# Earlier decay loads, exchanged PSUM banks and a later filter step in a Hyena and attention block on 8 cores

**Profile.** How to read it: one execution, slowest core, us unless ns; L and a number is a source line. 1 busy time by engine, 2 the same in 40 slices (tenths; PEclk the granted TensorE clock), 3 DMA queues, 4 the chain that set the end, 5 groups by cost and what they waited for, 6 DMA issues and landing times. The chain is left out here.

```text
span 823.8 us, 13772 instructions; the slowest of 8 cores (813.8 to 823.8 us)
## 1 busy us (share of the span) xinstructions
PE 708.1 (86%) x5782; PEld 567.8 (69%) x5782; DVE 439.3 (53%) x506; ACT 304.9 (37%) x375; POOL 139.3 (17%) x201
## 2 busy tenths in 40 slices
PE   2779999999999989999768989978989998765666
PEld 2559898899999889888654666746556565524445
DVE  3944267553643998626543432445566656451573
ACT  4822223132353555415432344333434344302141
POOL 4030000000000000000000440345353634111000
PEclk9569999999999999999985799999999999986688
DMA  8750230232443345617875234366777667752160
GB/s 217 237 161 26 80 100 30 99 105 93 141 157 107 103 154 159 199 53 229 255 173 188 81 104 102 103 181 184 173 199 182 187 167 185 233 142 69 63 219 25
DMA packets 66591, 116.68 MB, mean 142 GB/s; under 512 B 5698, under 2 KB 39714, under 8 KB 66402
## 3 DMA queue, kind: packets, MB, share of 16 engines
q1 hardware_dynamic: 57730, 90.59, 37.5%
q0 software_dynamic: 8800, 25.22, 10.8%
HBM read 77.51 MB, written 6.82 MB: 102 GB/s over the span
## 5 line engine op out<-in xcount | busy, mean ns | idle before, releaser
L122 DVE TENSOR_TENSOR win_split<-win_raw,win_split 128x2048 fp32r<-128x2048 f32 x40 | 91.4, 2290 | 51.0 <-ACT win_split L118 51.0
L118 ACT ACTIVATE win_split<-win_raw 128x2048 fp32r<-128x2048 f32 x40 | 76.3, 1911 | 43.4 <-PE psum L626 23.9
L1453 DVE TENSOR_TENSOR products<-psum,spectra 128x1024 f32<-128x1024 f32 x48 | 58.5, 1218 | 53.9 <-PE psum L1233 53.8
L344 PE MATMUL psum<-xa_high,win_split 128*128 128x512 f32 x192 | 78.2, 407 | 2.9 <-PEq L157 2.9
L1074 POOL TENSOR_TENSOR filter_folded<-filter_taps 128x512 f32<-128x512 f32 x48 | 60.7, 1286 | 74.2 <-DVE filter_taps L1431 43.7
L602 PE MATMUL psum<-xe_high,win_split 128*128 128x128 f32 (+2 forms) x320 | 59.4, 282 | 3.5 <-DVE win_split L122 3.5
L626 PE MATMUL psum<-win_split,xe_high 128*128 128x512 f32 x144 | 48.1, 412 | 11.1 <-DVE win_split L122 11.1
L346 PE MATMUL psum<-xa_high,win_split 128*128 128x256 f32 x192 | 54.2, 282 | 0.0
L348 PE MATMUL psum<-xb_high,win_split 128*128 128x256 f32 x192 | 54.2, 282 | 0.0
L396 ACT ACTIVATE z_pad<-psum,cols_in 128x1024 f32<-128x1024 f32 (+1 forms) x18 | 16.9, 936 | 98.8 <-PE psum L348 84.5
L602 PEld LDWEIGHTS psum<-xe_high,win_split 128*128 128x128 f32 x320 | 50.4, 192 | 4.3 <-DVE win_split L122 4.1
(11 more groups left out here) (212 smaller groups left out, 1625.9 us busy)
## 6 DMA issues: line engine op xcount, KB each, us to landing
win_raw<-in_w_in SPq DMA_DIRECT2D x40, 1024.0 KB, 6.4
decay_chunk<-in_decay SPq DMA_DIRECT2D x24, 256.0 KB, 9.4
filter_mid<-stage_filter SPq DMA_DIRECT2D x24, 256.0 KB, 4.8
filter_mid<-stage_filter POOLq DMA_DIRECT2D x24, 256.0 KB, 4.5
x_tok<-in_x_nat SPq DMA_DIRECT2D x8, 512.0 KB, 9.4
wout_raw<-in_w_out SPq DMA_DIRECT2D x4, 1024.0 KB, 14.1
v_tok_d<-z_tok POOLq DMA_DIRECT2D x6, 512.0 KB, 3.2
x_tok_d<-z_tok POOLq DMA_DIRECT2D x6, 512.0 KB, 3.3
```

Source lines behind the costliest of these rows:

```text
L118: act.activation(self.slot(u)[:, 0, :], self.raw[u % self.n_raw][:], ACT.Copy).then_inc(self.high_done, 1)
L122: dve.tensor_tensor(self.slot(u)[:, 1, :], self.raw[u % self.n_raw][:], self.slot(u)[:, 0, :].bitcast(F32), ALU.subtract).then_inc(self.lo ...
L344: pe.matmul(ps[:, 2 * (n % 2), :], w, xa[xp][:, k, 0:512], start=begin, stop=end)
L1453: dve.tensor_tensor(prod.rearrange("p (x k) n -> p x k n", x=2), ps[:, 4 + g % 2, :].rearrange("p (x n) -> p x n", x=2).unsqueeze(2).to_br ...
```

**Timings so far.**

- time, median of 3 runs: 826.76 us (824.44 to 830.25)
- the profiled execution: 825.55 us, span of its slowest core 823.8 us
- spans of the 8 cores: 813.8 to 823.8 us
- busy, slowest core: PE, DVE, ACT, POOL: 86%, 53%, 37%, 17%
- the periods with a filter step, start of periods 1, 2, 3, 4: about 590, 630, 669, 707 us
- PE idle before the `taps` matmuls (L1154) for the filter taps on DVE, 540 to 720 us: core 5: 6.3; core 7: 4.9; core 0: 4.1; core 4: 2.7; core 3: 2.5; core 1: 1.3 us

**Computes.**

```python
def _hyena(z_in, conv_w, conv_b, w1, b1, w2, b2, w3, b3, w4, freq, skip):
    zc = _short_conv(z_in, conv_w, conv_b).astype(jnp.float32)
    v, x1, x2 = jnp.split(zc, 3, axis=-1)
    k_f = _hyena_filters(L, w1, b1, w2, b2, w3, b3, w4, freq)   # h = MLP(t) * decay, then rfft
    y = x1 * _fft_conv(v, k_f[:, 0], skip[0])
    y = x2 * _fft_conv(y, k_f[:, 1], skip[1])
    return y

def _fft_conv(u, k_f, skip):
    U = jnp.fft.rfft(u, n=2 * L, axis=1)
    y = jnp.fft.irfft(U * k_f[None], n=2 * L, axis=1)[:, :L]
    return y + u * skip.astype(jnp.float32)

# reference(): S = 1024, D_MODEL = 1024, HY_WIDTH = 768
y_h = _hyena(hy_in, ...)
u_h = (y_h * silu(hy_gate)) @ w_hy_out
u_a = (dilated_attention(q, k, v) * silu(at_gate)) @ w_at_out
x = x + (sigmoid(mg_h) * u_h + sigmoid(mg_a) * u_a) @ w_out
```

**Modification.** Four edits. For chunks 3, 4 and 5 the loads of decay slices 2 and 3 are issued at the step `second(c, 1, 0)`, ahead of the regroup by time and of the loads of x1 and v; before, they were issued behind these, at `spectrum`. `last` uses PSUM banks 4, 5 and then 6, 7, where it used 6, 7 and then 4, 5, and so does `first` of the second convolution. The waits follow: `second(b, 0, 0)` waits for the copy of `first(c, 1, 0)`, not of `first(c, 1, 1)`; `last(c, 0)` waits for VectorE's read of the `own_last` before it. And `filter(f, 3)` comes after `second(b, 0, 1)`, no longer before it.

```diff
     of(f, "filter", 2)
     of(b, "second", 0, 0)
+    of(b, "second", 0, 1)
     of(f, "filter", 3)
-    of(b, "second", 0, 1)
     of(f, "first", 0, 0)
     of(b, "inverse", 0)
...
-    first_bank = lambda c, o, n: ((0, 2 if c else 0), (6, 4))[o][n]
+    first_bank = lambda c, o, n: ((0, 2 if c else 0), (4, 6))[o][n]
...
+                def load_dec_end(c):
+                    sync.wait_ge(taps_ready, 4 * c)
+                    mix.load_dec(sync, c, 2)
+                    mix.load_dec(sync, c, 3)
...
                 def second(c, o, g):
 
+                    if o == 1 and g == 0 and c + 3 < CHUNKS:
+                        load_dec_end(c + 3)
                     if o == 1 and g == 1:
...
                 def spectrum(c, g):
-                    if c + 1 < CHUNKS and g == 0:
-                        sync.wait_ge(taps_ready, 4 * c + 4)
-                        mix.load_dec(sync, c + 1, 2)
-                        mix.load_dec(sync, c + 1, 3)
+                    if c < 2 and g == 0:
+                        load_dec_end(c + 1)
...
                         if o == 0:
-                            pe.wait_ge(d_kept, latest(("second", c, o, g), "first", None, 1, 1))
+                            pe.wait_ge(d_kept, latest(("second", c, o, g), "first", None, 1, 0))
...
                 def last_product(c, n):
 
-                    bank = (6, 4)[n]
-                    if n == 0 and c:
-                        pe.wait_ge(own_kept, c)
+                    bank = (4, 6)[n]
                     step = ("last", c, n)
                     if n == 0:
-                        pe.wait_ge(i_kept, latest(step, "inverse"))
-                    else:
                         pe.wait_ge(prod_done, latest(step, "second"))
                         pe.wait_ge(y_ready, latest(step, "own_last"))
+                    else:
+                        pe.wait_ge(i_kept, latest(step, "inverse"))
+                        if c:
+                            pe.wait_ge(own_kept, c)
```

More of the change, by code:

```diff
@@ L1243, in inverse @@
                     elif c:
-                        pe.wait_ge(d_kept, nth["first", c - 1, 1, 0])
+                        pe.wait_ge(d_kept, nth["first", c - 1, 1, 1])
                     else:
@@ L1284, in own @@
                     pe.wait_ge(i_kept, latest(("own", c), "inverse"))
-                    pe.wait_ge(d_kept, nth["first", c, 1, 0])
+                    pe.wait_ge(d_kept, nth["first", c, 1, 1])
                     for r in range(2):
```

**Predicted.** The prediction took TensorE to bound the filter periods. It summed 6.3 us of decay waits and 2.1 us of copy waits to 8.4 us on core 5, about 7.5 us of kernel time: 819.3 us, range 815 to 824 us.

**Effect.** Change in run time: -0.72%.

The changed kernel takes 0.9928 of the time of the kernel before, 95% interval 0.9898 to 0.9957 (22 runs of each). Of the 826.45 us that the kernel before takes as median in these runs that is about 820.5 us, 5.9 us less (3.6 to 8.4 us by the interval). All ratios here leave out the runs in a slower state, with one die at a lower clock or with a time over 1.5% above the kernel's fastest run; 10 of the changed kernel's 22 are of this kind, so that the plain medians (826.33 and 826.45 us) show no difference.

The account below looks back on a forecast made before the run.

Parts of the forecast that it names:

- that term: Start of periods 1 to 3: TensorE's whole wait for taps behind late decay loads vanishes, 6.3 us on core 5.
- The exchanged banks: Second stage's wait for ScalarE's copy, 3.5 us in five places: four pieces of 0.52 us won, little in period 4.
- The forecast sum of 2.1 us: Second stage's wait for ScalarE's copy: the four pieces of 0.52 us should be won by the exchanged banks.
- The later filter step: Before the inverse: wins nothing by itself, as the 1.17 us there is VectorE's chain of products.
- Period 4: No filter step between: last waits about 0.4 us for VectorE's read, so little of the copy's 1.38 us is won.
- The strongest way to the other side: Periods 1 to 3: regroup held up, last waits some 2.5 us, taps' wait moves to x1; 829 us, no chance given.
- the 8.4 us of core 5: Gain summed on core 5: 6.3 us of waits for taps and 2.1 us of waits for the copy.
- 7.5 us of the kernel's time: Whole kernel: about this much of core 5's 8.4 us remains, as cores with less decay wait then end last.

**Why the prediction was right.**

It forecast 819.3 us, 7.5 us less, and a move of under 1% as the likeliest; the ratio of 0.9928 makes about 820.5 us, 5.9 us less.

**The main cause: decay slices 2 and 3 no longer come late.** Loaded behind x1 and v, they made VectorE wait with its filter taps near the start of periods 1 to 3 (a period is one round of the steps, with four chunks in work), and TensorE behind it, 1.3 to 6.3 us per core. With the earlier loads alone the kernel took 0.9941 of its time before, the waits were gone on every core, and periods 1 to 3 fell from 115.70 to 111.14 us on the mean. With all but the earlier loads the ratio was 0.9992 (0.9959 to 1.0024), and the waits stayed.

**The size of that term was taken too small for half of the cores: the clock was left out.** The prediction counted the waits alone, 6.3 us on the slowest core and 1.3 to 4.9 on others. Over the 8 cores the waits of TensorE for taps are 29.5 us (4.7 on core 2 and 3.0 on core 6, which the table ahead of the prediction leaves out), 3.7 on the mean, and the earlier loads won 4.6. Most of the rest is slower work after the wait: in the kernel before, on cores 0, 3, 4 and 7 the matmuls of periods 1 to 3 keep TensorE busy for 105.7 to 106.3 us, on the other four for 104.4, which is 0.8 us on the mean of the eight. Each of the four has one such stretch, behind a wait of 2.2 to 2.9 us. Core 4 of the kernel before shows it, first in the timeline of TensorE, then in windows (stretch, its length, busy us and instructions of PE, PEld, DVE, ACT, POOL, then granted clock, DMA share, GB/s):

```profile
593.33 1.04 PE L1171 MATMUL psum<-filter_folded,dft_sb 64*64 64x256 f32 x16
597.08 1.32 PE L1154 MATMUL psum<-w_all,h_t 64*128 64x256 f32 x8 [2.71 <-DVE filter_taps L1431]
598.34 3.40 PE L1214 MATMUL psum<-u_chunk,dft_sb 64*64 64x128 f32 x64
```

```profile
588.00:594.00 6.00, 6.00 (x116) 4.43 (x112) 0.58 (x2) 2.14 (x4) 1.25 (x2) 1.00 0.84 165
594.00:597.00 3.00, 0.37 (x8) 0.00 (x0) 1.20 (x2) 1.02 (x1) 0.00 (x0) 1.00 0.71 215
597.00:602.00 5.00, 4.92 (x81) 4.21 (x84) 2.45 (x4) 1.21 (x2) 4.88 (x5) 0.66 0.56 141
602.00:612.00 10.00, 8.23 (x108) 5.24 (x102) 4.21 (x8) 4.82 (x5) 3.68 (x7) 1.00 0.86 210
```

After 2.71 us of idleness the granted clock is 0.66 on the mean of the next 5 us, and the 64 matmuls of `first`, the transform's first stage, take 3.40 us, not 1.98: a further 1.4 us. A shorter window within these 5 us shows the lower level:

```profile
598.50:600.50 2.00, 2.00 (x40) 2.00 (x44) 1.23 (x1) 0.11 (x1) 1.99 (x3) 0.50 0.28 65
```

On this core the clock is still at 1.00 in the idle time (594 to 597 us) and falls to 0.50 about a microsecond after the work has begun again. The Trainium skill, page "TensorE: Matmul & The Clock Gate", Part 1, has the array at 1.2 GHz when idle and at 2.4 GHz when busy. The rows agree with these two levels, 0.50 and 1.00, of which 0.66 is a mixture.

On core 5, from which the sum was taken, the wait of 2.89 us was followed by no slower row, so this term came out right there: periods 1 to 3 took 117.40 us, and 110.92 us on the same core with the earlier loads alone, 6.5 us less. In the changed kernel the granted clock of core 4 is 1.00 from 586 to 690 us.

**The exchanged banks: by themselves half of what was forecast.** The wait of TensorE's second stage for ScalarE's copy of the first stage's result, 0.52 us in each of periods 0 to 3, was to be won by the banks. The wait is gone, but not all of it was won: with the earlier loads alone period 1 took 37.22 us, with the exchanged banks as well 36.96, and only with the filter step moved too 36.66. Of 0.56 us the banks bring 0.26. These differences are clear, since period 1 agrees to 0.03 us over the cores in each of the three kernels. The forecast sum of 2.1 us comes out only because the third edit makes up the rest.

**The later filter step: the other half, where nothing was forecast.** The prediction gave it no value by itself, since VectorE's chain of products, which begins with the second stage, bounds the inverse. It does, but the step stood ahead of half of the second stage. With the step put back there period 1 took 0.30 us more: TensorE, no longer held up by the copy, waits 0.22 us for GpSimd's folded taps, and VectorE then waits 0.22 us for TensorE before its second product, which it does not in the changed kernel. Whether the step would be worth nothing without the exchanged banks no run shows.

**Period 4: a stop that was not foreseen.** The prediction expected `last`, the convolution's last stage, to wait about 0.4 us for VectorE, and little of the 1.38 us of the copy's wait to be won. The 0.43 us before `last` are there (the row names no releaser, but on core 2 VectorE's product ends 0.11 us ahead), and the copy's wait gave way to something else: TensorE stops amid the matmuls of `first` for 2.5 to 5.5 us on six cores, and period 4 took 36.79 us on the mean, 36.27 before. With the first 4 MB of the output weights loaded later, that stop was 0.31 us on core 2 and period 4 took 32.38 us. TensorE waits there for a load of its instructions that comes late behind the weights: it goes on 1.2 to 1.5 us after that load has landed, on every core that stops. In the kernel before no core stops there, nor with the earlier decay loads alone; before, TensorE waits 2.1 to 5.0 us for the regrouped data_mid_b instead. Why the stop comes with the exchanged banks only is open in part. On core 2 that load begins, in the kernel before, 0.7 us after the start of `own_last`, the period's first step, when the weights have only just been issued. In the changed kernel it begins 8.4 us after that start, and still 2.6 us after it with the weights out of the way. Why it is asked for later there no run shows.

**The strongest way to the other side**, the regroup by DMA ahead of `last` held up by the decay loads or a wait for x1 in their place, did not come: the regroup was issued 1.2 us after the decay loads had been issued, and neither TensorE in `last` nor VectorE waited for a DMA in periods 1 to 3 on any core. The 829 us that the forecast gave to this way are the 826.8 us of before and the 2.5 us of the wait; the 2.1 us of the banks are not taken off.

**The nearness of the number is in part luck.** The step from the 8.4 us of core 5 to 7.5 us of the kernel's time was an estimate without working. That another core would end last came true (core 0 in the profiled execution). But the clock behind the waits, 0.8 us on the mean core, and the stop in period 4 were both left out; the first makes the gain larger, the second takes from it. On the mean core periods 1 to 3 won 6.3 us, where the waits for taps (3.7) and three pieces of 0.52 us make 5.3.

**What to carry to other kernels.**

Order the loads of one queue by when their data are wanted, not by the step that frees their buffer: 0.5 MB ahead of 1 MB brought no wait here, since x1 and v had time to spare. A load that is late by a different amount on each core can cost the kernel what it costs the unluckiest one: with late decay loads the core with the longest waits was among the last to end, before and with all but the earlier loads. TensorE may pay again in clock after the wait, so take a stall's price from the length of the whole period and not from the idle row alone. And test edits that touch the same stretch one by one: two of them shared a gain here that was forecast for one.

**What the hardware showed that was not expected.**

- A wait of 2.71 us was followed by a lower granted clock of TensorE on one core (0.66 over the next 5 us, at 0.50 within them, and 1.00 in the wait itself); one of 2.89 us was not on another.
- 4 MB of loads can stop TensorE where it waits for no semaphore. The stop of 5.52 us on core 2 comes behind the same 42 matmuls of `first` with and without the loads ahead of it, and shrinks to 0.31 us when the loads come later. What it waits for stands in the DMA records and not among the waits, which name no releaser ("issue"): a load of 16 KB on a queue of the kind "instruction", 1.2 to 1.5 us after whose landing TensorE went on at all 23 breaks of this kind in the four kernels with exchanged banks.
